# A transformer front in another order: x first in the queue, u ahead of attention, the output projection in two halves by rows

## The edit

x and ctx are issued first on the weight queue; before, ScalarE's queue issued them. The u projection is computed ahead of attention. All eight remaining modulation pieces, gt2 among them, go beside attention, one at a time. The projection's rows of the gating half (`True`) and of the attention half (`False`) become separate pieces, added to x one after the other; two of the gating pieces stand beside attention and two behind it. Splits of kv, u and out1 move from GpSimd to VectorE. In the router, the mean square becomes column 17 of the logits' accumulation, the scaled copy of x1 goes (the factor enters the selection matrix), and expert 0's part of that matrix is made first.

```diff
@@ ring order
-    for n, slot in zip(MODS[4:10], (2, 5, 6, 0, 1, 2)):
+    for n, slot in zip(MODS[4:], (2, 5, 6, 0, 1, 3, 4, 2)):
         mod_unit(*n, slot)
-    for h, slot, hslot in ((0, 5, 6), (1, 3, 4)):
+    for h, slot, hslot in ((0, 5, 6), (1, 0, 1)):
         unit(("out1", h), unit_rows(f"t_out1_{h}", 8, 512), 8, 512, slot, hslot)
-    mod_unit("gt2", 0, 0)
-    mod_unit("gt2", 1, 1)
-    SLOTS = (2, 5, 6, 3, 4, 0, 1)
+    SLOTS = (3, 4, 2, 5, 6, 0, 1)
@@ sp_program (the two lines leave act_program)
+        sp.e.dma_start(X[:], A["x"].rearrange("(t p) d -> p t d", p=P)).then_inc(*landed("x"))
+        sp.e.dma_start(XC, A["ctx"].rearrange("(t p) d -> p t d", p=P)).then_inc(*landed("ctx"))
         sp.e.dma_start(KC[:], kin).then_inc(*landed("consts"))
@@ pe_program, ahead of attention
+        for n2 in range(2):
+            straight(pe, ("u", n2), ("in", "u"), HL, n2, final=n2 == 1)
         pe.wait_ge("kr")
@@ pe_program, beside attention
+        def out_part(n2, spatial):
+            pe.wait_ge(*[("mixt" if spatial else "MT", i) for i in range(2)])
+            straight(pe, ("out1", n2, spatial), ("out1", n2 // 2), MT, n2 % 2, final=not spatial and n2 % 2 == 1,
+                     ks=range(4, 8) if spatial else range(4))
         def beside():
-            (u; mixed; six of mod_part with the mod_cols of the one before)
+            mod_part(*A1_MODS[0])
+            yield
+            mod_part(*A1_MODS[1])
+            mod_cols(*A1_MODS[0])
+            yield
...
+            for i in range(2):
+                mixed(i)
+                yield
+            for n in range(3, 8):
+                mod_part(*A1_MODS[n])
+                yield
+                if n < 6:
+                    mod_cols(*A1_MODS[n])
+                elif n == 6:
+                    shifted()
+                yield
             for n2 in range(2):
+                out_part(n2, True)
                 yield
@@ pe_program, behind attention
+        for n2 in range(2, 4):
+            out_part(n2, True)
         pe.stage("router")
...
         for n2 in range(4):
-            straight(pe, ("out1", n2), ("out1", n2 // 2), MT, n2 % 2, final=n2 % 2 == 1, ks=(4, 5, 6, 7, 0, 1, 2, 3))
+            out_part(n2, False)
             if n2:
                 logits(n2 - 1)
+            if n2 == 2:
+                x1_back(0)
...
-        mod_part("gt2", 0)
-        mod_part("gt2", 1)
@@ dve_program
-        dve.settle(dve.e.tensor_copy(affT, PS[0:16, banks.of["affT"], 0:256]), out_of("affT"))
-        cur = affT
+        cur = PS[0:16, banks.of["affT"], 0:256]
...
+            t = dve.e.tensor_scalar(SEL[:, i, 0, :], iota, post[:, i, 0:1], rs2[:, i:i + 1], ALU.is_equal, ALU.mult)
+        t.then_inc(*dve.mark(("sel", 0)))
@@ act_program, beside attention
+            for n, c in ((3, 4), (4, 6), (5, 0), (6, 2)):
                 mod_row(*A1_MODS[n])
                 yield
+                hi_piece(act, ("out1", 0), c)
+                yield
+            mod_row(*A1_MODS[7])
...
@@ pool_program
-        lo_all(pool, ("in", "kv"))
-        lo_all(pool, ("in", "u"))
-        lo_all(pool, ("out1", 0))
```

More of the change, by code:

```diff
@@ L52, in constants @@
     k[:, K_SIN:K_SIN + 64] = np.sin(ang).astype(f).reshape(2, P, 32).transpose(1, 0, 2).reshape(P, 64)
-    k[:, K_IOTA:K_IOTA + 32] = np.arange(32)[None, :]
-    k[:, K_SLOT] = r % 32
+    k[:, K_IOTA:K_IOTA + 32] = 1 + np.arange(32)[None, :]
+    k[:, K_SLOT] = 1 + r % 32
     k[:, K_INV:K_INV + 16] = (f(1.0) / (f(10000.0) ** (np.arange(0, 32, 2, dtype=f) / f(32)))).astype(f)[None, :]
@@ L57, in constants @@
     k[:, K_Q:K_Q + 16] = r[:, None] % 32 == np.arange(16)[None, :]
+    k[:, K_17 + 16] = 1.0
     return k
@@ L164, in body @@
     quarters = KC[:, K_Q:K_Q + 16]
+    last17 = KC[:, K_17:K_17 + 17]
     X = sb("X", 2, D)
@@ L340, in body @@
     sqa, sq2 = reg(2048, 512), [reg(2560 + 512 * i, 512) for i in range(2)]
-    wra = reg(3584, 8, 16)
+    wra = reg(3584, 8, 17)
     bbs = col(16)
@@ L506, in body @@
     A1 = [(i, n) for i in range(2) for n in range(4)]
-    A1_MODS = MODS[4:10]
+    A1_MODS = MODS[4:]
     GROUPS = ((0, 1), (1, 4), (4, 8), (8, 12), (12, 16))
@@ L785, in pe_program, with mixed @@
         pe.stage("attention")
-        def beside():
+        def mixed(i):
+            b = banks.take(("mixed", i), ALL6)
+            pe.wait_ge(banks.was["mixed", i], ("load", "w_s"), ("vn", 0), ("vn", 1))
+            for g in range(8):
+                m = pe.e.matmul(PS[64 * (g % 2):64 * (g % 2) + 64, b, 128 * (g // 2):128 * (g // 2) + 128],
+                                VV[:, i, 64 * g:64 * g + 64], WST[:, g, :], start=True, stop=True)
+            m.then_inc(*pe.mark(("mixed", i)))
@@ new lines, in out_part, with shifted @@
+        def out_part(n2, spatial):
+            pe.wait_ge(*[("mixt" if spatial else "MT", i) for i in range(2)])
+            straight(pe, ("out1", n2, spatial), ("out1", n2 // 2), MT, n2 % 2, final=not spatial and n2 % 2 == 1,
+                     ks=range(4, 8) if spatial else range(4))
+        def shifted():
+            b = banks.take("shift", ALL6)
+            pe.wait_ge(banks.was["shift"], "b2")
+            for k in range(8):
+                m = pe.e.matmul(PS[:, b, 0:16], ab[:, 5, k:k + 1].to_broadcast([P, 128]), wr[:, k, :], start=k == 0, stop=k == 7)
+            m.then_inc(*pe.mark("shift"))
@@ new lines, in beside @@
+        def beside():
+            mod_part(*A1_MODS[0])
[3 more added lines that the diff above has]
+            yield
+            mod_part(*A1_MODS[2])
+            mod_cols(*A1_MODS[1])
+            yield
+            mod_cols(*A1_MODS[2])
+            yield
[9 more added lines that the diff above has]
+                    shifted()
+                yield
@@ L788, in beside @@
             for n2 in range(2):
-                straight(pe, ("u", n2), ("in", "u"), HL, n2, final=n2 == 1)
+                out_part(n2, True)
                 yield
[L791 to L805, removed]
         side = beside()
@@ L854, in logits @@
                 for i in range(2):
[L855 to L858, removed]
+                    m = pe.e.matmul(PS[:, OB[i], 0:17], XT[:, k, 128 * i:128 * i + 128], wra[:, k, :], start=k == 0,
+                                    stop=False)
         def mean_square(sq, first):
@@ L862, in mean_square, with x1_back @@
                 for i in range(2):
-                    m = pe.e.matmul(PS[:, OB[i], 0:1], sq[:, 256 * k + 128 * i:256 * k + 128 * i + 128],
-                                    ones[:, 0:1], start=first and k == 0, stop=not first and k == 1)
+                    m = pe.e.matmul(PS[:, OB[i], 0:17], sq[:, 256 * k + 128 * i:256 * k + 128 * i + 128],
+                                    last17, start=False, stop=not first and k == 1)
             if not first:
-                m.then_inc(*pe.mark("ms2", ("ms2", 0), ("ms2", 1)))
-        pe.wait_ge(("mixt", 0), ("mixt", 1), ("MT", 0), ("MT", 1))
+                m.then_inc(*pe.mark("ms2"))
+        def x1_back(h):
+            for i in range(2):
+                transposes(pe, ("x1t", i, h), ALL6, [XT[:, 4 * h + k, 128 * i:128 * i + 128] for k in range(4)])
+        for i in range(2):
+            banks.take(("ms2", i), (OB[i],))
         for n2 in range(4):
-            straight(pe, ("out1", n2), ("out1", n2 // 2), MT, n2 % 2, final=n2 % 2 == 1, ks=(4, 5, 6, 7, 0, 1, 2, 3))
+            out_part(n2, False)
+            if n2 == 1:
+                pe.wait_ge(banks.was["ms2", 0], banks.was["ms2", 1])
             if n2:
                 logits(n2 - 1)
+            if n2 == 2:
+                x1_back(0)
         pe.wait_ge("sqa")
@@ L877, in pe_program @@
         mean_square(sq2[0], False)
[L878 to L882, removed]
-        mod_part("gt2", 0)
-        mod_part("gt2", 1)
[L885 to L889, removed]
+        x1_back(1)
         b = banks.take("g2", ALL6)
@@ L896, in pe_program @@
         m.then_inc(*pe.mark("g2"))
+        b = banks.take("affT", ALL6)
+        pe.wait_ge(banks.was["affT"], "aff")
+        for i in range(2):
+            m = pe.e.transpose(PS[0:16, b, 128 * i:128 * i + 128], aff[:, i, :], ident)
+        m.then_inc(*pe.mark("affT"))
         b = banks.take("post", ALL6)
@@ L908, in gather @@
                 b = banks.take(("xe", q, kh), group)
-                pe.wait_ge(banks.was["xe", q, kh], ("sel", 0), ("sel", 1))
+                pe.wait_ge(banks.was["xe", q, kh], ("sel", 0) if q == 0 else ("sel", 1))
                 for kk in range(4):
@@ L1182, in dve_program @@
         for h in range(2):
+            if h == 0:
+                lo_piece(dve, ("in", "kv"), 0)
+                lo_piece(dve, ("in", "kv"), 2)
             mod_col("sc1", h)
@@ L1194, in dve_program @@
                                         ALU.subtract).then_inc(*dve.mark(("h", k - 1)))
+            if h == 0:
+                lo_piece(dve, ("in", "kv"), 4)
+                lo_piece(dve, ("in", "kv"), 6)
         lo_all(dve, ("in", "q"))
```

(156 more changed lines are left out.)

15 lines of the change are left out of this document (6 added, 9 removed).

## What the kernel has to compute

```python
sh1, sc1, gt1, sh2, sc2, gt2 = adaln(c, w_mod, b_mod)     # silu(c) @ w_mod + b_mod, six rows of 1024
hl = rmsnorm(xl, g_mix) * (1 + sc1) + sh1                  # hc: the same with ctx and c_ctx
q, k, v = ...                                              # 8 query heads, 2 key/value heads of 64; rope on q, k
attn = gqa_attend(q, [k_l, k_c], [v_l, v_c])               # 256 queries on 512 keys
u, vv = split(gelu(hl @ w_gm)); vv = rmsnorm(vv, v_gain)
gm = u * (w_s @ vv + b_s)                                  # spatial gating, chunks of 128 tokens
x1 = xl + gt1 * (concat([attn, gm]) @ w_out)               # w_out: rows 0-511 attention, 512-1023 gating
h2 = rmsnorm(x1, g_ffn) * (1 + sc2) + sh2
aff = softmax(h2 @ w_router)                               # 16 experts; each takes its top 32 tokens
x2 = x1 + gt2 * scatter(gate * (silu(xe @ w1) * (xe @ w3)) @ w2)
# then rmsnorm and a second block of two attention layers, untouched by the change
```

## Baseline

| | before |
|---|---|
| median of 3 runs | 1498.93 us |
| profiled execution | 1500.1 us, span 1498.3 us |
| PE / DVE / ACT / POOL busy | 69% / 22% / 17% / 9% of the span |
| PE by slice (slices 1 to 10) | 3 7 7 9 6 9 7 6 6 7 |
| DMA by slice (slices 1 to 10) | 9 4 6 5 2 5 6 9 9 9 |
| GB/s by slice (slices 1 to 10) | 400 183 253 248 96 227 247 431 427 427 |
| chain that ended last | DMA 54%, PE 31%, DVE 8%, ACT 5% |

### Profiler output for the unedited kernel

How to read it: one execution, slowest core, us unless ns; L and a number is a source line. 1 busy time by engine, 2 the same in 40 slices (tenths; PEclk the granted TensorE clock), 3 DMA queues, 4 the chain that set the end, 5 groups by cost and what they waited for, 6 DMA issues and landing times.

```text
span 1498.3 us, 14665 instructions
## 1 busy us (share of the span) xinstructions
PE 1033.8 (69%) x6403; PEld 517.0 (35%) x6403; DVE 332.0 (22%) x779; ACT 253.9 (17%) x514; POOL 130.1 (9%) x100
## 2 busy tenths in 40 slices
PE   3779697676657566665665665666566588889976
PEld 2566483212212111111111111111111487779875
DVE  2575512000000100000000000000000547545661
ACT  1434402000000000000000000000000455434451
POOL 0240200000002000000000000000000263300022
PEclk8889687879897787888877878777868799899998
DMA  9465256999999999999999999999999251134401
GB/s 400 183 253 248 96 227 247 431 427 427 428 428 426 428 428 428 428 428 427 428 430 427 427 428 428 427 427 430 428 427 427 111 187 72 64 147 152 171 31 42
DMA packets 34992, 483.20 MB, mean 322 GB/s; under 512 B 3886, under 2 KB 3888, under 8 KB 5744
## 3 DMA queue, kind: packets, MB, share of 16 engines
q1 hardware_dynamic: 33696, 477.81, 76.1%
q10 hardware_dynamic: 832, 3.15, 0.5%
q0 software_dynamic: 400, 1.31, 0.2%
HBM read 481.21 MB, written 1.05 MB: 322 GB/s over the span
## 4 chain that ended last, share of the span: by engine, by line
DMA 54%; PE 31%; DVE 8%; ACT 5%; issue 1%; POOL 1%; DVEq 0%; POOLq 0%; ACTq 0%
DMA ring<-in_t_w 52%; PE PS L479 7%; PE PS L467 6%; PE PS L927 5%; PE PS L974 2%; PE PS L457 2%; DMA S<-in_ctx 1%; PE PS L657 1%; ACT S L593 1%; PE PS L732 1%; PE PS L752 1%; ACT RR L432 1%; PE PS L834 1%; DVE RR L438 1%; PE PS L913 1%
## 5 line engine op out<-in xcount | busy, mean ns | idle before, releaser
L927 PE MATMUL PS<-ring,S 128*32 128x512 f32 x2048 | 323.1, 765 | 211.2 <-DMA ring<-in_t_w 208.7
L974 PE MATMUL PS<-ring,S 128*32 128x512 f32 x1024 | 180.0, 839 | 110.2 <-DMA ring<-in_t_w 102.0
L927 PEld LDWEIGHTS PS<-ring,S 128*32 128x32 f32 x2048 | 63.3, 126 | 457.2 <-DMA ring<-in_t_w 330.1
L467 PE MATMUL PS<-RR,SR 128*128 128x512 f32 (+4 forms) x376 | 108.1, 393 | 15.5 <-DVE RR L635 6.8
L974 PEld LDWEIGHTS PS<-ring,S 128*32 128x32 f32 x1024 | 34.2, 133 | 237.0 <-DMA ring<-in_t_w 157.6
L438 POOL TENSOR_TENSOR RR<-ring,RR 128x1024 fp32r<-128x1024 f32 (+2 forms) x43 | 93.0, 2191 | 239.3 <-ACT RR L432 239.3
L479 PE MATMUL PS<-SR,RR 128*128 128x256 f32 x608 | 98.0, 293 | 2.3 <-DVE RR L1402 2.3
L487 ACT ACTIVATE S<-PS 128x512 f32<-128x512 f32 (+3 forms) x58 | 32.5, 566 | 382.4 <-PE PS L457 339.6
L457 PE MATMUL PS<-KC,S 128*128 128x128 f32 (+1 forms) x338 | 55.8, 318 | 51.1 <-DVE S L1375 13.0
L479 PEld LDWEIGHTS PS<-SR,RR 128*128 128x128 f32 x608 | 89.0, 202 | 4.0 <-DVE RR L1402 2.5
L432 ACT ACTIVATE RR<-ring 128x1024 fp32r<-128x1024 f32 (+3 forms) x95 | 89.2, 1004 | 6.1 <-DMA ring<-in_t_o_g 4.6
(11 more groups left out here) (277 smaller groups left out, 971.9 us busy)
## 6 DMA issues: line engine op xcount, KB each, us to landing
ring<-in_t_w SPq DMA_DIRECT2D x192, 2048.0 KB, 31.3
ring<-in_t_mod SPq DMA_DIRECT2D x12, 2048.0 KB, 11.3
ring<-in_t_out SPq DMA_DIRECT2D x6, 2048.0 KB, 7.8
ring<-in_t_e_g SPq DMA_DIRECT2D x2, 2048.0 KB, 8.0
ring<-in_t_o_q SPq DMA_DIRECT2D x2, 2048.0 KB, 7.9
ring<-in_t_o_k SPq DMA_DIRECT2D x2, 2048.0 KB, 7.8
ring<-in_t_o_v SPq DMA_DIRECT2D x2, 2048.0 KB, 7.7
ring<-in_t_o_g SPq DMA_DIRECT2D x2, 2048.0 KB, 8.3
```

What stands on the lines that cost most here:

```text
L467: m = pe.e.matmul(PS[:, b, 0:width], l_, r_, start=(k == 0 and n == 0), stop=(k == k8 - 1 and n == 2))
L927: m = pe.e.matmul(PS[32 * j:32 * j + 32, b, :], XE[:, 2 * k + kk, 32 * e_:32 * e_ + 32], place[name, e_, k][:, kk, 512 * j:512 * j + 512], ...
L974: m = pe.e.matmul(PS[q:q + 32, b, :], HT[e_ % 2][:, 128 * s + 32 * j:128 * s + 32 * j + 32], place["w2", e_, j][:, s, 512 * dh:512 * dh + ...
```

## Measured

The kernel now needs 3.3% less time.

The kernel after takes 1450.68 us (median of four runs, 1443.64 to 1453.15) against 1498.67 us in the same comparison: a ratio of 0.9669, 95% interval 0.9633 to 0.9705. That is 48.0 us less, 16.3 us under the forecast and 1.3 us under its range. The profiled execution took 1443.64 us, the shortest of the four.

The account below looks back on a forecast made before the run. Transfers pace the expert stream from about 245 to 1163 us, so a shorter front moves the end: 12 + 7 + 9 + 7 - 3 = 32 us less, predicting 1467 us, range 1452 to 1483.

Parts of the forecast that it names:

- the sum: Whole front: 12 + 7 + 9 + 7 - 3 = 32 us less, passing to the end nearly whole.
- The mechanism: Front to end: the expert stream, about 245 to 1163 us, is untouched; the end moves with the first expert matmuls, 244.82 us.
- The start: Start of the front: leading the one queue, x and ctx should be there at about 9 us; 12 us gained.
- u moved into the hole: Before attention: u's projection, 12.28 us, moves into TensorE's 8.6 us wait for the rotated queries; hole 8 us, counted 7.
- the 1 us charged for VectorE's splits: At u's new place: VectorE takes over GpSimd's splits of u, so the 8 us gain counts as 7.
- Attention, charged 3 us for its extra work: Attention steps: two more pieces and more splits on VectorE, minus 3 us.
- The rival: Attention: side work does not fit, last slots free too late to refill the ring before the experts; 1506 us, chance 0.05 slower.
- The output projection, forecast 9 us: After attention, about 26 us in all: half no longer needs attention's result, partly fills the 8.3 us hole; 9 us gained.
- The tail, forecast 7 us: Router's tail: the gt2 modulation, 3.62 us, leaves it with its evictions and the scaled copy of x1; 7 us gained.

## Review

### Why the prediction had the direction right and the size too small

The change made the kernel 48.0 us faster (1498.67 to 1450.68 us), where 32 us were forecast. The main cause is that the experts' weight stream starts 53.4 us earlier, at 191.41 us instead of 244.82 us, and is then as long as before (921.8 and 922.2 us). Of the 53.4 us, 34.1 are idle time of TensorE, which fell from 71.4 to 37.3 us in the front; the other 19.3 are the same matmuls done in 154.1 us instead of 173.4 us, at a mean granted clock of 0.95 instead of 0.82.

The step that failed is the sum. It took every duration as it stood in the trace of before and had no term for the clock, which rose as the waits went; its 32 us lie near the 34.1 us of idle time alone. By stretch, its largest error is the charge for more work beside attention, 8.7 us and with the wrong sign; next is the output projection, 5.3 us.

**The mechanism: the front sets the end nearly one for one.** Right. In the traces of all seven kernels of this case it is 921.8 to 923.5 us from the first expert matmul to the end of the last unit's. With x and ctx put back on ScalarE's queue the experts start 11.1 us later and the time is 8.1 us longer. With three parts of the change alone (x and ctx first, u's low pieces on VectorE, one high piece per turn on ScalarE) they start 25.9 us earlier than before, and the time falls by 24.7 us (1501.15 to 1476.48 us).

**The start, forecast 12 us.** Right but small: the stretch to the first projection of q became 14.6 us shorter. The queue order is 11.1 us of it: x lands 5.0 us and ctx 7.0 us after its issue, against 13.4 and 22.2 us beside the weight queue. The DMA page of the Trainium skill, "DMA: Bandwidth & Descriptors", section "Queues, rings and completion order", says that an engine with work on several queues takes turns between them; the landing times here agree. The other 3.5 us stay when x and ctx are put back. About half of them is TensorE's shorter wait for the split weights of k and v, 3.9 instead of 5.6 us; with x and ctx first but those low pieces still on GpSimd the wait was 5.6 us. No run moved them alone, and where nothing was edited this stretch still differed by up to 1.8 us between traces, so the smaller shares are not certain.

**u moved into the hole, forecast 7 us.** Mis-sized: 11.0 us. TensorE's idle time here fell by 8.6 us, the whole hole, so the 1 us charged for VectorE's splits did not show; the other 2.4 us are matmuls at a granted clock of 1.00 instead of 0.89, which the step did not count. It named GpSimd's splitting of u beside the rotation of the queries, and this was indeed what made most of the hole: four of VectorE's operations took 1.88 to 2.56 us each beside GpSimd's pieces, and take 0.42 us otherwise. With those pieces given to VectorE, and u left beside attention, the stretch became 4.7 us shorter and TensorE's wait fell from 8.6 to 3.6 us; u's place, with VectorE's low pieces of vv earlier too, goes with the other 6.3 us. "SBUF — State Buffer" of the Trainium skill, sections "SBUF: two separate sides" and "Who interferes with whom", says that a VectorE instruction with both inputs in SBUF contends with a GpSimd instruction that reads SBUF, and that the loser waits for the whole instruction; the operations' 2.56 us beside GpSimd's 2.46 us agree.

**Attention, charged 3 us for its extra work.** This step failed in its sign: attention became 5.7 us shorter (61.85 to 56.20 us). The extra work did come, 96 more matmuls of some 11 us together. But TensorE had waited 14.1 us in this stretch (8.3, 3.4, 1.6 and 0.8 us) and waits 3.3 us after; and as the granted clock is 1.00 instead of 0.85, its busy time grew by 5.2 us only. Part of the wait was made by the side work's arrangement: ScalarE made two high pieces (1.9 us) at a time between exponentials and evictions. One piece at a time in the kernel before, with VectorE's low pieces two turns later, cut the 8.3 us wait to 5.5 us, attention by 4.1 us and the experts' start by 8.1 us. For the rest of the wait TensorE had nothing beside it, since its side list of before ends at 152 us, halfway through attention; two pieces of the projection put near the end of attention are worth 4.9 us. The rival, that the side work would not fit and the kernel take 1506 us, fell.

**The output projection, forecast 9 us.** Mis-sized: 14.3 us. The projection's own matmuls behind attention went from 25.8 us (192 of them) to 16.8 us (144), so 8.9 us, but the agreement is in part luck: only a quarter of them left this stretch, and 3.0 us are the clock. The step took 14.09 us as the price of the first half. That was its price at the lower clock: after the 8.3 us wait the granted clock was 0.50 from 165 to 170 and from 175 to 190 us, while the second half of the same projection took 2 x 5.83 = 11.66 us at 1.00. With the wait shortened to 5.5 us the first half took 11.75 us; in the kernel after 96 matmuls take 11.08 us. "TensorE: Matmul & The Clock Gate" of the Trainium skill, section "What's actually happening", says that the clock is gated by how busy the array has been of late; the two levels around this wait agree. What the step had not counted is 5.4 us, most of it the router's shift matmuls, which left this stretch (3.5 us at the lower clock), and a wait of 1.5 us ahead of the transposes of x1, which went.

**The tail, forecast 7 us.** Right in size, 7.8 us, but not by its terms alone. The gt2 modulation's matmuls, 3.6 us, are gone from it as forecast. Its evictions and the scaled copy could show only in TensorE's waits, and these fell by 1.0 us in all. Another 2.4 us are half of the transposes of x1, which now stand ahead of the tail. No run took these apart.

**From 53.4 us to 48.0 us.** The profiled execution is 56.5 us shorter in span (1498.3 to 1441.8 us), more than the front gives. The second block, untouched, took between 328.6 us (the kernel after) and 334.9 us in the seven profiles of this case, and the other three runs of the kernel after are 5 to 10 us longer than the profiled one. That they had a longer second block fits, but they left no trace; it stays open.

### What to carry to other kernels

A stretch in which one engine waits has two prices: the wait, and the work behind it at the lower clock (19.3 of 53.4 us here), so read a duration at the granted clock of its own rows before it goes into a sum. Beside a latency chain, one short piece of side work per turn cost less here than two (2.8 us of one wait), and work spread to the chain's end filled waits; before charging side work, add up the waits that it can fill (14.1 us here). When an operation takes six times its usual duration on the chain, look at what GpSimd does at that moment before moving anything.

### What was not expected of the hardware

The hold between VectorE and GpSimd shows both ways. In the kernel after, GpSimd's first step of the queries' norm, on 128x8 elements, starts among VectorE's low pieces of u and takes 2.28 us; before it took 0.24 us. With u's low pieces moved to VectorE and no other edit it took 2.28 us as well, where it started among them. The timeline of GpSimd in the kernel after:

```profile
66.76 2.28 POOL L489 TENSOR_SCALAR st<-st 128x8 f32<-128x8 f32 x1 [3.71 <-DVE st L1248]
69.12 1.67 POOL L490 TENSOR_TENSOR st<-st,KC 128x8 f32<-128x8 f32 x1
...
74.34 2.28 POOL L489 TENSOR_SCALAR st<-st 128x8 f32<-128x8 f32 x1 [3.55 <-DVE st L1248]
```

It is paid twice, some 2 us each on the way to the rotated queries, and hidden there: the rotation ends at 81.2 us, and u's matmuls keep TensorE busy until 90.7 us.

The clock also did not rise as soon as work resumed: in the kernel before TensorE was busy without a gap from 177.8 us on and was still granted 0.50 at 190 us.
